# Hybrid decoder step with a mixture of experts: the last pass's outputs stay in SBUF and are added by TensorE through one-hot matrices, and the second products of the pass before it move up

**Profile.** The page is one execution under the profiler, slowest core; times in us unless marked ns, Lnnn a source line. Parts: engine busy times, 40 slices in busy tenths (PEclk is TensorE's granted clock), DMA queues, the critical chain, the costliest instruction groups (busy, mean ns, idle before and its releaser), DMA issues.

```text
span 1377.9 us, 32116 instructions
## 1 busy us (share of the span) xinstructions
PE 1235.7 (90%) x13648; PEld 944.1 (69%) x13648; DVE 651.4 (47%) x1458; ACT 393.7 (29%) x828; POOL 471.7 (34%) x396
## 2 busy tenths in 40 slices
PE   6988899989999999999999999986878999998950
PEld 6878689879978987987997897875774333333320
DVE  2847854246246245524624635546764432211228
ACT  2234134225223423422522342232202122211113
POOL 1615682263236237226423624624210121111100
PEclk9999999999999999999999999997889999999985
DMA  9896636935843873683584384259058999999967
GB/s 262 268 249 184 212 109 216 284 103 161 275 151 108 255 238 109 214 279 111 162 274 149 98 272 141 80 188 74 20 196 336 401 419 414 416 413 416 404 237 313
DMA packets 218007, 317.28 MB, mean 230 GB/s; under 512 B 15476, under 2 KB 188224, under 8 KB 209272
## 3 DMA queue, kind: packets, MB, share of 16 engines
q1 hardware_dynamic: 205256, 277.42, 60.1%
q10 hardware_dynamic: 6272, 20.88, 4.7%
q0 software_dynamic: 6336, 16.92, 3.1%
HBM read 294.93 MB, written 26.48 MB: 233 GB/s over the span
## 4 chain that ended last, share of the span: by engine, by line
PE 71%; DVE 10%; DMA 9%; issue 5%; SPq 3%; ACT 1%; POOL 0%; POOLq 0%; DVEq 0%; ACTq 0%
PE psum L1922 19%; PE psum L1918 9%; PE psum L2700 7%; PE psum L2250 6%; DMA arena<-in_exp_w 6%; PE psum L2723 4%; PE psum L2111 3%; PE psum L1862 3%; DMA y_d<-arena 2%; PE psum L1880 2%; DVE arena L1484 2%; PE psum L2037 2%; PE psum L2039 1%; PE psum L2157 1%; PE psum L1935 1%
## 5 line engine op out<-in xcount | busy, mean ns | idle before, releaser
L1922 PE MATMUL psum<-arena 128*128 128x256 f32 (+3 forms) x1536 | 310.6, 355 | 4.6 <-issue 4.6
L1922 PEld LDWEIGHTS psum<-arena 128*128 128x128 f32 x1536 | 254.5, 194 | 33.9 <-issue 5.3
L2700 PE MATMUL psum<-arena 128*64 128x512 f32 (+1 forms) x800 | 166.3, 630 | 14.8 <-DMA arena<-in_exp_w 14.1
L1918 PE MATMUL psum<-arena 128*128 128x128 f32 x1152 | 139.3, 281 | 3.6 <-DVE arena L1326 3.6
L1918 PEld LDWEIGHTS psum<-arena 128*128 128x128 f32 x1152 | 134.8, 196 | 6.3 <-issue 5.8
L1484 DVE COPY_PREDICATED arena<-arena,psum 128x128 f32<-128x128 int32 x280 | 85.2, 304 | 110.2 <-PE psum L2111 103.2
L2700 PEld LDWEIGHTS psum<-arena 128*64 128x64 f32 (+1 forms) x800 | 51.4, 137 | 112.7 <-issue 109.6
L879 POOL TENSOR_TENSOR arena<-arena 128x768 f32<-128x768 f32 (+1 forms) x32 | 59.2, 1849 | 192.0 <-ACT arena L1119 186.9
L2250 PE MATMUL psum<-arena 128*128 128x256 f32 x512 | 117.9, 389 | 0.8 <-ACT arena L1202 0.8
L2250 PEld LDWEIGHTS psum<-arena 128*128 128x128 f32 x512 | 98.8, 196 | 14.9 <-ACT arena L1202 1.2
L2501 POOL DMA_INDIRECT y_d<-arena x22 | 22.1, 1005 | 207.9 <-DVE arena L2624 207.6
(11 more groups left out here) (427 smaller groups left out, 2026.5 us busy)
## 6 DMA issues: line engine op xcount, KB each, us to landing
arena<-in_w_in SPq DMA_DIRECT2D x96, 1024.0 KB, 6.0
arena<-in_exp_w SPq DMA_DIRECT2D x96, 1024.0 KB, 18.2
arena<-in_w_out SPq DMA_DIRECT2D x32, 1024.0 KB, 5.7
arena<-in_w_in SPq DMA_DIRECT2D x24, 512.0 KB, 5.3
arena<-y_d SPq DMA_DIRECT2D x16, 512.0 KB, 12.2
arena<-in_x_prompt ACTq DMA_DIRECT2D x15, 512.0 KB, 5.7
arena<-in_w_in SPq DMA_DIRECT2D x8, 576.0 KB, 4.5
arena<-in_w_in SPq DMA_DIRECT2D x8, 560.0 KB, 4.1
```

The costliest lines, as they stand in the source:

```text
L1918: ins = mm(b[:, j * P:(j + 1) * P], w[:, c, j * P:(j + 1) * P], hT[:, c, :], start=(c == 0), stop=(c == KC - 1))
L1922: ins = mm(b[:, 0:n], hT[:, c, :], w[:, c, 0:n], start=(c == 0), stop=(c == KC - 1))
L2700: ins = mm(bank[2 + q % 2][at:at + width, :].rearrange("p (m n) -> p m n", m=2), xT[q][:, c, at:at + width], w13[n % NB][:, :, c, :], star ...
```

**Timings so far.**

| | us |
|---|---|
| median of 3 runs | 1376.21 (1373.87 to 1377.04) |
| the profiled execution's own time | 1379.84 |
| its span in the trace | 1377.9 |
| TensorE busy in the span | 1235.7 (90%) |
| VectorE busy in the span | 651.4 (47%) |
| mean granted clock of TensorE | 0.949 of full speed |
| SyncE issues the loads of `y2_d` (L2866) | from 1336.2 |
| VectorE, first operation of the nine closing tiles (L2907), 1.28 us in the median | starts from 1338.4 to 1367.3 |

**Computes.**

```python
def _hier_moe(x, ...):            # top-1 of 4 groups, then top-2 of 8 experts inside the group
    ...
    for gi in range(N_GROUPS):
        h = silu(einsum('td,edf->tef', x, w1[e0:e1])) * einsum('td,edf->tef', x, w3[e0:e1])   # f = 256
        h = h * gate[:, gi, :, None]
        y = y + einsum('tef,efd->td', h, w2[e0:e1])

h2 = _rms_norm(x, norm2_g)
x = x + _hier_moe(h2, ...)
y = _rms_norm(x, final_norm_g)
```

**Patch.** The scatter of the last pass (q = 21) is dropped. Its outputs stay in `Y[1]`; TensorE adds them to the residual in PSUM: for each tile an identity product of x2 (`residual`), then a product with a one-hot matrix whose ones are replaced by the gate of each place (`hot`). VectorE's first sum reads that PSUM tile in place of x2. The rows of `y2_d` that the last pass would have written are filled with zeros early on by a scatter. The gates go to DRAM (`gate_d`) and are gathered from there, one for each place of the last pass. `mm2(20)` moves in front of `mm1(21)` on TensorE, and `put_y(20)` in front of `silu(21)` on VectorE and ScalarE. The closing tiles' order becomes 0, 1, 2, 3, the tile of 8 rows, 4, 5, 6, 7. Semaphores, the buffers of the overflow loop and memory for `last_idx` change with it (left out below where they only rename).

```diff
@@ trunk, whole table
             whole_table(slice(SOON, TILES))
+            cp(last_idx, table[:, NQ - 1:NQ])
...
@@ experts
+    hot = [flat[6][:, D + P * n:D + P * n + P] for n in range(NTT)]
+    place_f, gate_s = (flat[6][:, D + P * NTT + 16 * n:D + P * NTT + 16 * n + 9] for n in range(2))
+    gate_s = gate_s[:, 0:1]
+    sums_at = [psum[:, D * n:D * n + D] for n in (0, 2, 1, 3)]
+    sequence = list(range(4)) + [NT] + list(range(4, NT))
...
+    def y_free(q):
+
+        return 16 * (q // NX) + 16 * (q % NX)
...
@@ sync
-                sp.dma_start(x2[t], x2_d[ROWS[t], :]).then_inc(step("r_in"), 16)
+                sp.dma_start(x2[t], x2_d[ROWS[t], :]).then_inc(step("r_soon" if t < 4 else "r_in"), 16)
...
@@ gpsimd
-        pool.wait_ge(lasting["rows_stored"], 32)
+        outputs_stored(pool)
+        pool.wait_ge(trunk_step("once_pe"), late["positions_made"])
+        nc.gpsimd.memset(Y[1], 0.0).then_inc(trunk_step("pool_const"), 1)
+        pool.wait_ge(trunk_step("pool_const"), 6)
         for q in range(NX, AHEAD):
             gather(q)
-        for q in range(NQ):
+        for q in range(NQ - 1):
             if q + AHEAD < NQ:
                 gather(q + AHEAD)
+            if not q:
+                hold(pool)
+                pool.indirect_dma_start(y2_d, bass.IndirectOffsetOnAxis(ap=last_idx, axis=0), Y[1], None,
+                                        bounds_check=2 * N_ROWS - 1, oob_is_err=False).then_inc(step("y_out1"), 16)
             if q:
                 scatter(q - 1)
-        scatter(NQ - 1)
+        reach(pool, "xg_in1", 16 * (NQ // 2))
+        reach(pool, "gates_out", 48)
+        reach(pool, "hot", 1)
+        hold(pool)
+        pool.indirect_dma_start(gate_s, None, gate_d, bass.IndirectOffsetOnAxis(ap=last_idx, axis=0),
+                                bounds_check=2 * N_ROWS - 1, oob_is_err=False).then_inc(step("g_last"), 16)
+        scatter(NQ - 2)
...
@@ scalar
         for q in range(SOON, NQ):
+            if q == NQ - 1:
+                put_y(q - 1)
             silu(q)
-            put_y(q - 1)
+            if q < NQ - 1:
+                put_y(q - 1)
             if q + 2 < NQ:
                 put_xT(q + 2)
+            if q == SOON + 3:
+                reach(act, "gates", 1)
+                for n, at in ((NT - 1, 0), (1, NT - 1), (1, NT)):
+                    count = NS if at == NT - 1 else P
+                    first = 2 * FIRST_ROW[SLOT_TILE[at]]
+                    act.dma_start(gate_d[first:first + 2 * n * count, :].rearrange("(t p k) o -> p t (k o)", t=n, k=2),
+                                  gate_v[0:count, at:at + n, :], allow_slow_non_contiguous=True).then_inc(step("gates_out"), 16)
...
@@ vector
+        def last_hot():
+            reach(dve, "mm1", LAST_QUAD[N_EXP - NB + 2] + 1)
+            reach(dve, "mm2", LAST_QUAD[N_EXP - NB + 2] + 1)
+            v.memset(gate_s, 0.0).then_inc(step("hot"), 1)
+            then(v.tensor_copy(place_f[:, 0:1], tokens[:, NQ - 1:NQ]))
+            for n in range(NTT - 1, -1, -1):
+                ins = v.tensor_scalar(place_f[:, n:n + 1], place_f[:, 0:1], -float(ROWS[n].start), None, ALU.add)
+            then(ins)
+            reach(dve, "g_last", 16)
+            for n in range(NTT):
+                ins = v.scalar_tensor_tensor(hot[n], iota, place_f[:, n:n + 1], gate_s.to_broadcast([P, P]), ALU.is_equal, ALU.mult)
+            ins.then_inc(step("hot"), 1)
...
         for q in range(SOON, NQ):
             if q + AHEAD < NQ:
                 indices(q + AHEAD)
+            if q == NQ - 1:
+                put_y(q - 1)
             silu(q)
-            out_rows(q)
-            put_y(q - 1)
+            if q < NQ - 1:
+                out_rows(q)
+                put_y(q - 1)
             put_hT(q)
             if q + 2 < NQ:
                 put_xT(q + 2)
...
+            if q == NQ - 2:
+                last_hot()
         put_y(NQ - 1)
...
@@ tensor
+        def residual(n):
+            if not n:
+                after(pe, "xT_a", NQ - 1)
+                after(pe, "xT_b", NQ - 1)
+                reach(pe, "r_soon", 64)
+            elif n == 1:
+                after(pe, "y_a", NQ - 2)
+                after(pe, "y_b", NQ - 2)
+            else:
+                reach(pe, "r_in", 16 * (NTT - 4))
+            R = slice(0, NS if sequence[n] == NT else P)
+            for b in range(2):
+                ins = mm(sums_at[n % 4][R, 512 * b:512 * b + 512], ident[R, R], x2[sequence[n]][R, 512 * b:512 * b + 512],
+                         start=True, stop=False, skip_group_check=True)
+            ins.then_inc(step("x2_mm"), 1)
...
-        for q in range(SOON, NQ):
+        for q in range(SOON, NQ - 1):
             mm1(q)
             mm2(q - 1)
             turn_h(q)
             if q + 2 < NQ:
                 transposes(q + 2)
+        mm2(NQ - 2)
+        mm1(NQ - 1)
+        turn_h(NQ - 1)
+        residual(0)
         mm2(NQ - 1)
+        residual(1)
...
@@ tensor, behind the overflow loop
+        for n, t in enumerate(sequence):
+            if n >= 2:
+                if n >= 4:
+                    reach(pe, "f_half", n - 3)
+                elif n == 3:
+                    reach(pe, "y_all", 1)
+                late["residual"](n)
+            elif not n:
+                reach(pe, "hot", 2)
+                reach(pe, "y_a", NQ)
+                reach(pe, "y_b", NQ)
+            R = slice(0, NS if t == NT else P)
+            for b in range(2):
+                ins = mm(sums_at[n % 4][R, 512 * b:512 * b + 512], hot[t][:, R], Y[1][:, 512 * b:512 * b + 512],
+                         start=False, stop=True, skip_group_check=True)
+            ins.then_inc(step("t_mm"), 1)
...
-    sequence = [NT] + list(range(NT))
...
@@ sync, loads of y2_d
         for t in sequence:
+            if t == 4:
+                reach(sp, "mm1", NQ)
             load_y(t)
...
@@ vector, sums(n)
+            reach(dve, "t_mm", n + 1)
             half = X[n % 2]
-            v.scalar_tensor_tensor(half[R, :], y2[t][R, 0:D], gate[R, 2 * slot_of(t):2 * slot_of(t) + 1], x2[t][R, :],
+            v.scalar_tensor_tensor(half[R, :], y2[t][R, 0:D], gate[R, 2 * slot_of(t):2 * slot_of(t) + 1], sums_at[n % 4][R, :],
                                    ALU.mult, ALU.add).then_inc(step("f_half"), 1)
```

More of the change, by code:

```diff
@@ L336, in slot_sizes @@
 def slot_sizes():
-    return [D] * (3 * NX) + [1] * (2 * NX) + [2 * NTT, TILES, TILES]
+    return [D] * (3 * NX) + [1] * (2 * NX) + [2 * NTT, TILES, TILES, 1]
 def slot_memory(arena, at):
@@ L345, in slot_memory @@
     idx = [ap.bitcast(I32) for ap in parts[3 * NX:5 * NX]]
-    gate, table, tokens = parts[5 * NX:]
+    gate, table, tokens, last_idx = parts[5 * NX:]
     return (parts[0:NX], parts[NX:2 * NX], parts[2 * NX:3 * NX], [idx[0:2], idx[2:4]], gate,
-            table.bitcast(I32), tokens.bitcast(I32))
+            table.bitcast(I32), tokens.bitcast(I32), last_idx.bitcast(I32))
 def preloaded(e):
@@ L370, in build @@
         y2_d = nc.dram_tensor("y2_d", (2 * N_ROWS, D), F32, kind="Internal").ap()
+        gate_d = nc.dram_tensor("gate_d", (2 * N_ROWS, 1), F32, kind="Internal").ap()
         so_d = nc.dram_tensor("so_d", (NS, D), F32, kind="Internal").ap()
@@ L394, in build @@
                                    x2_d, h2_d, lg, rows_d, so_d, w13, w2, lasting, slots)
-                experts(nc, block, step, late, A, O, bank, const, masks_f, x2_d, h2_d, lg, y2_d, kept, w13, w2, lasting, slots)
+                experts(nc, block, step, late, A, O, bank, psum, const, masks_f, x2_d, h2_d, lg, y2_d, gate_d, kept, w13, w2, lasting, slots)
 def trunk(nc, ctx, block, A, O, arena_cols, take, psum, bank, const, masks, x2_d, h2_d, lg, rows_d, so_d, w13, w2, lasting, slots):
@@ L524, in trunk @@
     last_junk = x
-    X, xT_flat, Y, idx, gate, table, tokens = slots
+    X, xT_flat, Y, idx, gate, table, tokens, last_idx = slots
     l_oh, l_S, l_tmp, l_tile_hot, l_slot_hot, l_scratch, l_pos, l_uw, l_uw_i, l_parts_i, l_parts, l_columns, l_addr_i, l_place_i, l_place, l_late = pieces(
@@ L559, in trunk @@
     once = {name: (group, names.index(name)) for group, names in ONCE.items() for name in names}
-    sems, late_part = {}, {}
+    sems, late_part = {}, {"positions_made": once["l_pos_mm"][1] + 1}
     def step(name):
@@ L2361, in expert_signals @@
             ("DMA", "s_tail", 16 * 2, "o_weights"),
+            ("DVE", "la hk", NTT, "gates hot"),
+            ("PE", "vn_mm o2_mm", NT, "x2_mm t_mm"),
+            ("DMA", "preloaded preloaded_b", 96, "r_soon gates_out"),
+            ("POOL DMA", "xg_in1", 16 * (NQ // 2), "g_last"),
             ("POOL DMA", "xg_in0 y_out0", 16 * ((NQ + NX - 1) // NX), "o_x o_stored")):
@@ L2364, in expert_signals @@
             signals[now] = (was, value)
-    rows_in = [f"y2_in{t}_{k}" for t in range(NTT) for k in range(2)]
-    for b in range(NB):
+    rows_in = [f"y2_in{t}_{k}" for t in [NT] + list(range(NT)) for k in range(2)]
+    last_two = [(N_EXP - 2) % NB, (N_EXP - 1) % NB]
```

(63 more changed lines are left out.)

**After the run.** Change in run time: +0.66%.

The median is 1386.0 us (1379.53 to 1390.48), that of the kernel before beside it 1377.04 us. The ratio is 1.0066 with a 95% interval of 1.0038 to 1.0094: 0.66% slower, some 9 us (5 to 13). The profiled execution took 1384.45 us, its span is 1382.6 us.

A forecast was written before the change was run, and what follows sets the result against it. Weights bound the expert stage until about 1280 us, then TensorE's order, the last scatters and row loads, and VectorE from 1338.45; 0.3 + 2 + 1.5 gave near +4 us, 1380 us, range 1373.5 to 1388.

The forecast's parts named there:

- The last scatter's landing ceases to set the start of the closing tiles, but TensorE is no earlier: End of the expert stage: row loads no longer set the tail's start; TensorE ready about 1338.7 against 1338.45, +0.3 us.
- The gather queues behind pass 19's scatter and holds VectorE: Before the copy of quad 20's outputs: VectorE waits for gathered gates, so quad 21's gate starts near 1328.5, +2 us.
- a half clock only for the closing tiles: Tail: a granted clock of 0.50, as where TensorE idles now, would cost some 6 us more, outside the sum.
- Zeroed rows and gate packets in the saturated stage: Weight-bound expert stage: 0.5 MB of zeros (1.3 us) and about a thousand small gate packets add 1 to 2 us.
- The closing tiles keep their pace with TensorE's pairs beside them: Closing tiles: TensorE's added products, 3.65 us per four steps, just fit beside VectorE's 3.6 us spacing at full clock.

**Why the prediction had the direction right and the size too small.**

The change made the kernel slower by 0.66%, some 9 us; +4 us was predicted. The time lay in the stated range, but two terms of the sum were less than half of what the runs showed, and a third was missing.

The main cause is not the one-hot products. It is the side work that the change put in: the gates' round trip through DRAM and the zeroed rows. Two places lose about 5 us each in the trace, counted from the trunk's last routing products: the weight stream, whose last long wait ends after 247.6 us against 242.6, and the join at the end, where the first sum comes 28.6 us after the copy of pass 19's outputs against 23.9. In the traced execution the first is for the most part VectorE's wait for the zeros, the second its wait for the late gather and TensorE's lower clock behind that. With the gather of the gates issued earlier, with the gates stored in 128 packets (a layout with which the last pass gets other tokens' gates, so that kernel does not compute the layer) and without the wait for the zeros, but with the kept outputs, the one-hot products, the zeros and the moved product all in place, the stream's end came back to 242.8 us and the whole count to 335.7 us (before 334.2, after 345.2); the timed ratio fell from 1.0066 (1.0038 to 1.0094) to 1.0028 (1.0005 to 1.0050), intervals that overlap a little.

Step by step:

- *The last scatter's landing ceases to set the start of the closing tiles, but TensorE is no earlier: +0.3 us.* Right in what it says, though the durations listed for it (first products done at 1326.4, then 4, 1.8, 3.65, 1.8 and 1.8 us) add up to 1339.5 and not 1338.7, so that the term should have been +1.0. The row loads were issued at 1334.0 us and the first sum waited 3.0 us for TensorE, until 1343.6. Even with the gates gathered early the first sum came 23.9 us after the copy of pass 19's outputs, which is where it stood before: what the dropped scatter gave was taken up by the product in front of pass 21's first products and by the added pairs.
- *The gather queues behind pass 19's scatter and holds VectorE: +2 us.* That VectorE is held is right, the term is mis-sized: 4.7 us, by the run with the gather moved forward alone (first sum after 23.89 us instead of 28.61). That the scatter in front is what makes the gather slow is not shown: issued one pass earlier, right behind pass 18's scatter, it took 7.3 us, against 7.5. VectorE's delay is the 1.9 us that was estimated (the clamp at 1328.5, first products ended at 1326.6). The rest came of TensorE's clock: it stood 4.6 us, the granted clock was 0.50 from 1331 to 1336, the residual pair took 3.62 us and the second products 4.59, where the run with the early gather, idle for 2.8 us, had 1.88 and 3.65. The prediction priced all of these at full clock and named a half clock only for the closing tiles, where it was 1.00. Moving the residual pair in front of the turn did not help (28.2 us): the second products then took 5.79 us. Putting the moved second products of pass 20 back did not help either (28.2 us), since VectorE stood for the gates all the same.
- *Zeroed rows and gate packets in the saturated stage: +1 to 2 us.* Mis-sized: 5.1 us for both. The zeros were priced as bytes. What they cost at the start of the stage is a wait: VectorE's copy of pass 1's output indices waited 3.6 us for them, TensorE stood as long, and without that wait the second products of pass 1 started after 38.8 us instead of 44.6. Behind the wait the DMA engines stood partly idle (share 0.80): from 50 to 70 us behind the routing products 307 GB/s moved, against 406 before, 2.0 MB less, which is 4.7 us at 417 GB/s (estimate). So in the traced execution nearly all of the stream's loss lies there. The gate packets also take throughput: from 90 to 120 us, while most of them went out, 376 to 410 GB/s moved in the six kernels that send 1032 of them, 415 to 419 in the three that do not. Put alone into the kernel before, they came with an end of the stream 2.2 us later.
- *Missing: TensorE's clock behind the last long wait for weights.* The products behind it took 8.8 us instead of 7.1, as the wait was 3.7 us and not 2.9. That is the 1.7 us between the stream's end and the copy of pass 19's outputs. With the packets alone in the kernel before it appeared too (wait 3.9 us, products 8.5); where the wait was 2.8 to 2.9 us, in three runs, they took 7.07.
- *The closing tiles keep their pace with TensorE's pairs beside them.* Right: 32.8 us against 33.3, three operations of 1.28 us a tile, the clock at 1.00.

On the small packets, the Trainium skill, "DMA: Bandwidth & Descriptors", section "Queues, rings and completion order", states that each DMA engine takes turns between the queues that have work, a packet at a time. The trace is in keeping with that, without showing the turns: in the run without the wait for zeros the weights' queue (SyncE's) moved 2.6 MB in the 10 us in which the last gate packets were on ScalarE's queue, and 3.5 MB in the next 10 us, without any. On the clock, the Trainium skill, "TensorE: Matmul & The Clock Gate", section "HAM oscillation — how this bites in real kernels", states that waits for data between groups of products let the clock fall, so that the next group starts slow. The trace agrees: the products took 8.77 us behind a wait of 3.71 us, 7.07 behind one of 2.88.

What stays open: how the stream's 5 us divide. Each of these intervals is from one execution, and executions of one kernel spread over more than 10 us in time. Four kernels with the same work up to pass 18 ended their streams after 246.5 to 250.4 us, so single traces do not settle 2 or 3 us. Both mends together (no wait for the zeros, gates in 128 packets) brought the end well below that, back to 242.8 us. Without the wait alone it was 248.1 us, although no throughput was lost from 50 to 70 us (414 GB/s); the packets cost that run some 2 us (385 GB/s from 90 to 120 us, against 415; estimate), and where the rest went was not found. With the 128 packets alone it came to 244.6 us, 3.0 less than in the kernel after; but its second products of pass 1 were already 3.0 us earlier, before any gate was stored, as VectorE stood only 1.9 us for the zeros. Two kernels with the small packets whose stage began as early ended their streams 2.0 to 2.2 us later than that, which agrees with the 2.2 us of the packets alone, but is no more than executions differ by. The wait for weights and the clock behind it were not changed by themselves, and no run has the early gather with pass 20's second products put back, so what that move costs by itself is not known.

**What to carry to other kernels.**

Price side traffic of a change by what waits for it and what it displaces, not by its bytes: a semaphore that gains a new count can hold an engine whose buffer the new transfer never touches, and 8 KB in a thousand packets came with up to 1.2 MB less moved in a saturated stage (376 GB/s over 30 us, against 415). Issue the fetch of a small operand well ahead of its use, here a pass earlier, above all where an engine has other work behind the wait. Where TensorE is to stand a few microseconds, price the products behind that at the lower clock as well, and read the granted clock of that stretch after the change.

**What the runs showed of the hardware that was not expected.**

- 1032 packets of 8 B, recorded with 9 ns each (0.58 us for each of 16 engines in all), went with 376 to 410 GB/s over 30 us in six kernels, where the three kernels without them moved 415 to 419; the DMA share stayed at 1.02 in all.
- A gather of 128 values of 4 B, issued 1.3 us behind a scatter of 0.5 MB on the same queue, took 7.5 us to land, and 7.3 us in the run in which both it and the scatter in front of it were one pass earlier.
- The length of an idle time did not settle the clock behind it: after 2.78 us of idle time in front of the same turn, the residual pair took 1.88 us in one run and 2.89 us in another.
- VectorE's sum of 128x1024 took 1.28 us with one operand in PSUM, as it did with all of them in SBUF.
